# Latent attention: one value product per head, with a bank and a 64-row copy of its own, in place of one per pair of heads

### Which function is being tuned?

```python
for blk in range(s // Q_BLOCK):
    q0 = blk * Q_BLOCK
    kend = q0 + Q_BLOCK
    scores = jnp.einsum('bqhd,bkhd->bhqk', q[:, q0:kend], k[:, :kend]).astype(jnp.float32) * scale
    causal = (q0 + jnp.arange(Q_BLOCK))[:, None] >= jnp.arange(kend)[None, :]
    scores = jnp.where(causal, scores, -jnp.inf)
    probs = jax.nn.softmax(scores, axis=-1).astype(v.dtype)
    outs.append(jnp.einsum('bhqk,bkhd->bqhd', probs, v[:, :kend]))
return jnp.concatenate(outs, axis=1).reshape(bsz, s, MLA_W)
```

### What was edited?

Each head's product is a job of its own (mo0 to mo7 in place of mo0 to mo3), issued three units behind the head's last scores, with a bank of its own. Of that bank only the head's 64 rows are written, and DVE copies these 64 rows to the same place as before, behind the third unit of the next head. ACT's wait before it overwrites a half of PTs is for the product of the head that last used this half.

```diff
-def ends_pair(unit):
-    return unit[0] % 2 == 1 and unit[1] == NT - 1
+def ends_head(unit):
+    return unit[1] == NT - 1
+
+def head_rows(h):
+    return slice(64 * (h % 2), 64 * (h % 2) + 64)
...
-        if n > AHEAD and ends_pair(units[n - AHEAD - 1]):
-            a.append(f"mo{units[n - AHEAD - 1][0] // 2}")
+        if n > AHEAD and ends_head(units[n - AHEAD - 1]):
+            a.append(f"mo{units[n - AHEAD - 1][0]}")
...
-                job = f"mo{h // 2}"
-                pe.e.wait_ge(*pe.emptied(job))
-                ps = bank_of(job)
-                for hh in (h - 1, h):
-                    pe.e.wait_ge(*pe.taken(f"mt{hh}_{NT - 1}"))
-                    pt = PTs[hh % 2]
-                    for j in range(NT):
-                        i = mm(ps[64 * (hh % 2):64 * (hh % 2) + 64, j * P:T], VT1[:, j, hh * 64:hh * 64 + 64],
-                               pt[:, j, j * P:T], start=j == 0, stop=j == NT - 1)
-                i.then_inc(pe.fills(job), 1)
+                pe.e.wait_ge(*pe.emptied(f"mo{h}"))
+                ps = bank_of(f"mo{h}")
+                pe.e.wait_ge(*pe.taken(f"mt{h}_{NT - 1}"))
+                pt = PTs[h % 2]
+                for j in range(NT):
+                    i = mm(ps[head_rows(h), j * P:T], VT1[:, j, h * 64:h * 64 + 64], pt[:, j, j * P:T], start=j == 0, stop=j == NT - 1)
+                i.then_inc(pe.fills(f"mo{h}"), 1)
...
-                if n > AHEAD and ends_pair(units1[n - AHEAD - 1]):
+                if n > AHEAD and ends_head(units1[n - AHEAD - 1]):
                     mo(units1[n - AHEAD - 1][0])
...
-                sc.e.wait_ge(*sc.taken(f"mo{c}"))
+                sc.e.wait_ge(*sc.taken(f"mo{2 * c + 1}"))
...
-                sc.e.wait_ge(*sc.filled(f"mo{(h - 2) // 2}"))
+                sc.e.wait_ge(*sc.filled(f"mo{h - 2}"))
...
-            if i_ == 2 and h % 2 == 0 and h:
-                p = h // 2 - 1
-                dv.e.wait_ge(*dv.filled(f"mo{p}"))
-                ps = bank_of(f"mo{p}")
-                V.tensor_copy(OM[p], ps[:, :]).then_inc(dv.takes(f"mo{p}"), 1)
+            if i_ == 2 and h:
+                values_out(dv, h - 1)
             if n == len(units1) - 1:
-                dv.e.wait_ge(*dv.filled("mo3"))
-                ps = bank_of("mo3")
-                V.tensor_copy(OM[3], ps[:, :]).then_inc(dv.takes("mo3"), 1)
+                values_out(dv, h)
+
+        def values_out(dv, h):
+
+            dv.e.wait_ge(*dv.filled(f"mo{h}"))
+            rows = head_rows(h)
+            V.tensor_copy(OM[h // 2][rows], bank_of(f"mo{h}")[rows, :]).then_inc(dv.takes(f"mo{h}"), 1)
```

More of the change, by code:

```diff
@@ L1314, in dve_A @@
                 mla_prob_dve(dv, n)
-            dv.e.wait_ge(*dv.taken("mo3"))
+            dv.e.wait_ge(*dv.taken(f"mo{HM - 1}"))
             dv.e.wait_ge(*dv.taken("moss"))
```

### What does the profiler show before the change?

One profiled execution on the slowest core, in us unless ns is written; L12 is line 12 of the kernel. 1 busy time (PEld: TensorE's weight loads), 2 busy tenths in 40 slices (PEclk: granted clock), 3 DMA queues, 4 the chain that ended last, 5 costly groups with the idle time before them and its releaser, 6 DMA issues.

```text
span 2361.1 us, 31167 instructions
## 1 busy us (share of the span) xinstructions
PE 2273.6 (96%) x12636; PEld 1665.9 (71%) x12636; DVE 1252.7 (53%) x2158; ACT 759.2 (32%) x1200; POOL 712.9 (30%) x331
## 2 busy tenths in 40 slices
PE   8988888999999999999999999999999999999999
PEld 3555566754444776688888888888767887888887
DVE  5664666555556417753457675110576436676600
ACT  2545222141111434332343333233544224333311
POOL 4320000020000332244444444444223444444443
PEclk9999989999999999999999999999999999999999
DMA  4242100169998532123233332223212333333322
GB/s 177 71 126 79 38 2 2 74 268 389 421 420 331 200 95 72 45 90 98 90 98 98 95 95 87 98 84 116 72 51 72 93 97 98 92 96 98 98 87 92
DMA packets 78863, 289.70 MB, mean 123 GB/s; under 512 B 7232, under 2 KB 8640, under 8 KB 78208
## 3 DMA queue, kind: packets, MB, share of 16 engines
q1 hardware_dynamic: 74656, 280.12, 34.4%
q0 software_dynamic: 1152, 4.19, 0.4%
q10 hardware_dynamic: 2912, 3.37, 0.4%
HBM read 277.90 MB, written 18.15 MB: 125 GB/s over the span
## 4 chain that ended last, share of the span: by engine, by line
PE 85%; DVE 9%; issue 3%; ACT 2%; DMA 0%; ACTq 0%; POOL 0%; DVEq 0%; SPq 0%; another core or an unknown queue 0%
PE bank L2144 12%; PE bank L2146 12%; PE bank L2145 12%; PE bank L1704 5%; PE bank L2294 3%; PE bank L2295 3%; PE bank L2296 3%; DVE arena L491 3%; PE bank L1006 2%; PE bank L1732 2%; PE bank L2129 2%; PE bank L2130 2%; PE bank L2131 2%; DVE arena L497 2%; PE bank L649 1%
## 5 line engine op out<-in xcount | busy, mean ns | idle before, releaser
L1877 POOL TENSOR_TENSOR ring_low<-ring,W_high 128x1024 fp32r<-128x1024 f32 x252 | 605.9, 2405 | 1102.8 <-ACT W_high L501 1102.8
L2144 PE MATMUL bank<-H_high,W_high 128*128 128x512 f32 x1408 | 555.0, 394 | 7.9 <-ACT arena L501 5.9
L501 ACT ACTIVATE W_high<-ring 128x1024 fp32r<-128x1024 f32 x264 | 279.9, 1060 | 857.3 <-PE bank L2146 551.8
L2146 PE MATMUL bank<-H_high,ring_low 128*128 128x512 f32 x1408 | 548.2, 389 | 0.0
L2145 PE MATMUL bank<-H_low,W_high 128*128 128x512 f32 x1408 | 548.1, 389 | 0.0
L2144 PEld LDWEIGHTS bank<-H_high,W_high 128*128 128x128 f32 x1408 | 264.3, 188 | 77.8 <-issue 23.2
L2145 PEld LDWEIGHTS bank<-H_low,W_high 128*128 128x128 f32 x1408 | 264.3, 188 | 55.5 <-issue 1.9
L2146 PEld LDWEIGHTS bank<-H_high,ring_low 128*128 128x128 f32 x1408 | 264.3, 188 | 55.3
L491 DVE TENSOR_TENSOR arena<-bank,root 128x512 f32<-128x512 f32 x116 | 79.7, 688 | 292.4 <-PE bank L2146 292.2
L501 ACT ACTIVATE arena<-bank 128x512 f32<-128x512 f32 (+5 forms) x189 | 81.5, 449 | 283.1 <-PE bank L970 73.2
L497 DVE SCALAR_TENSOR_TENSOR arena<-arena 128x512 f32<-128x512 f32 (+2 forms) x64 | 118.0, 1844 | 99.0 <-ACT arena L505 98.4
(11 more groups left out here) (297 smaller groups left out, 3402.4 us busy)
## 6 DMA issues: line engine op xcount, KB each, us to landing
ring<-in_stream SPq DMA_DIRECT2D x287, 512.0 KB, 3.6
arena<-in_stream SPq DMA_DIRECT2D x22, 2048.0 KB, 20.4
arena<-in_stream SPq DMA_DIRECT2D x18, 1024.0 KB, 17.4
ring<-in_stream SPq DMA_DIRECT2D x5, 2048.0 KB, 17.9
H<-in_stream SPq DMA_DIRECT2D x5, 2048.0 KB, 22.5
sorted_x<-in_zero_row SPq DMA_DIRECT2D x4, 2048.0 KB, 12.9
arena<-sorted_x SPq DMA_DIRECT2D x15, 512.0 KB, 19.3
cst<-in_stream SPq DMA_DIRECT2D x7, 1024.0 KB, 18.5
```

The source lines that it names most:

```text
L501: return S.activation(o, i, f)
L1877: return G.tensor_tensor(ring_low[:, slot, :], ring[:, slot, :], W_high[:, s % 2, :].bitcast(F32), ALU.subtract)
L2144: mm(ps[:, :], wh[:, k, :], H_high[:, k, :], start=k == 0, stop=False)
L2146: i = mm(ps[:, :], wl[:, k, :], H_high[:, k, :], start=False, stop=k == KD - 1)
```

### How long did it take before?

| | us |
|---|---|
| median of 3 runs | 2357.76 |
| lowest and highest | 2348.43, 2365.8 |
| the profiled execution's own time | 2362.92 |
| its span | 2361.1 |

### Faster or slower?

| | before | after |
|---|---|---|
| median us, 22 runs each | 2357.53 | 2365.62 |
| lowest and highest | 2348.43, 2365.91 | 2361.67, 2371.04 |
| span of the profiled execution | 2361.1 | 2364.2 |
| first scores of the attention | 132.6 | 132.1 |
| last scores of the attention | 217.8 | 225.4 |

The last four rows are starts, in us of the profiled executions' spans; so the units begin at 132.6 us and not at the 145 us given above.

What follows compares the result with a forecast made beforehand. PE, with 7.0 us of holes waiting for DVE and ACT, was taken to limit the latent attention. Terms -3 - 2.5 + 1.5 = -4 us gave 2353.5 us, within 2345 to 2362, with chance 0.96 of within 1%.

Steps and rivals of the forecast that it cites:

- 3 us of PE's waits closed: Latent attention: DVE and ACT get new scores sooner, closing 3 of PE's 7.0 us of waits for them.
- 2.5 us won at the end of the attention: Attention's tail: head 6's product leaves it, saving 1.6 to 4 us depending on the clock; 2.5 taken.
- 1.5 us lost to further copies and bank waits: Attention: four more 0.68 us DVE copies and two more bank waits of PE for ACT cost 1.5 us on the path.
- Column counts of PE do not change: Value products on PE: splitting pairs leaves the columns processed unchanged; no cost was entered for it.
- head 7 alone meets the low clock: Attention's tail: case where only head 7's product runs at the low clock, saving 1.6 us; otherwise 4 us.
- Nearly all beside PE: Attention: the four further DVE copies, 0.68 us each, were to run nearly all alongside PE's work.
- The forecast's own way to a slower kernel: Attention: PE's columns alone set the stretch, nothing closes, copies and bank waits cost +4.3 us, giving 2362; no separate chance given.

### Why was the prediction wrong?

Forecast were 2353.5 us within 2345 to 2362, a gain of 4 us, added up from 3 us of PE's waits closed, 2.5 us won at the end of the attention and 1.5 us lost to further copies and bank waits; measured were 2365.6 us, a loss of 0.3% (ratio 1.0029, interval 1.0017 to 1.0040). Direction and range both missed.

**The main cause.** The value product of each head is on the chain that sets the attention's end, and split in time it needs more of PE for the same columns. Issued behind its partner, the odd head's product overlaps on PE with the end of the even head's, as the two write different 64 rows: 3.76 us on the chain for both at the full clock, 3.86 us with the gap between them. Issued alone, each takes 2.30 us, 4.60 us for two. Over the four pairs the chain of waits has 20.2 us of products after and 17.3 us before (17.7 with the gaps). The test that isolates it keeps every product at its new place with its own bank, and lets the matmuls of one head write the two 64-row halves in turn: a product then takes 1.43 us, and the kernel 2359.94 us, ratio 1.0006 (0.9993 to 1.0019, which meets the change's interval only at its end), in spite of one more DVE operation for each head. It was also seen from both sides at the pair's old place: the two heads' matmuls in turn take 2.31 us, and the kernel gets faster than before (ratio 0.9984, 0.9970 to 0.9998); both heads in the same 64 rows take 4.45 us.

The executions of one kernel vary with their mean granted clock, so the clearest comparison is between those with the same mean, 0.988: before took 2359.2 us (average of 7), the change 2363.8 us (10), and the change with overlap inside each head's product 2359.6 us (4). At an equal clock the change costs 4.6 us, and the overlap given back takes 4.2 of them away.

The Trainium skill, "TensorE: Matmul & The Clock Gate", section "Why this matters for your kernels", says that small-M matmuls whose outputs land in distinct column groups run together. The chains here agree for outputs of 64 rows: 2.31 us for two heads, 2.30 us for one.

**"Column counts of PE do not change", so the product's price on PE was put at nothing.** The counts held, and were wrongly taken for "PE's time does not change". The trace of before already showed the first head's eight records in 2.30 us and six of its partner's in 1.46 us at the full clock; the forecast added them up to 3.9 us for the pair and took each head's product as half as long. It took 2.30 us. This is the step that failed first. It is worth 2.9 us of chain, or 2.4 us with the gaps.

**ACT's 11.6 us of waits for a pair's product would shrink and close 3 of PE's 7.0 us of holes.** The waits went, but the holes (PE's own waits for DVE and ACT) stayed: PE waits 6.0 us for DVE (before 5.6) and 2.1 us for ACT (1.4). ACT was off the path, and its wait was worth nothing.

**Head 6's product leaves the tail behind the last scores, 2.5 us.** From the last head's full-width scores to the sum of squares it did get shorter, from 11.6 us to 9.9 us; this is 1.7 us, where 1.6 were forecast for the case that head 7 alone meets the low clock. But head 6's product now stands ahead of those scores: from the scores before to these it takes 3.45 us in place of 0.76 us. Together the end became 1.0 us longer. The forecast counted where the product left and not where it went. With heads 6 and 7 together again and the rest split, the kernel took 2363.34 us, not slower than with all split.

**Four copies and two bank waits, 1.5 us on the path.** The mechanism was right and the size about so: the chain has 1.96 us of copies after and 0.68 us before, 1.3 us more. PE has one further bank wait of 0.76 us, behind head 0's product; it does not come on top, as by the starts of the scores head 0's copy and this wait together cost 0.6 us. The timeline of after shows the wait, and how the copy of head 6 gets into the tail, between a multiplication by DVE and the reciprocal of the last unit:

```profile
161.86 0.55 PE L735 MATMUL bank<-matrices,arena 128*128 128x128 f32 x3 [0.76 <-ACT arena L506]
...
228.24 0.42 DVE L499 TENSOR_SCALAR arena<-arena,small 128x384 f32<-128x384 f32 x1
228.58 0.68 DVE L1377 COPY arena<-bank 64x512 f32<-64x512 f32 x1
...
229.18 0.15 DVE L1366 RECIPROCAL small<-small 128x1 f32<-128x1 f32 x1
```

Half as many rows do not make it shorter: 0.68 us for 64x512 as for 128x512. "Nearly all beside PE" was too hopeful: with every copy made twice the ratio rose from 1.0029 to 1.0053, and from 2363.8 us to 2370.0 us among the executions at 0.988, though 1.6 us of that was a collision with POOL.

**The forecast's own way to a slower kernel**, in which no wait closes and all four copies and both bank waits fall on the path (+4.3 us, 2362 us), named the right direction but not the main cause: the lost overlap is not in it, and copies and bank waits cost about 1.3 us and not 4.3.

**What stays open.** In the profiled executions the stage grew by 6.4 us. By the starts of the scores, the steps with the products of the first three pairs account for 2.4 us, head 0's copy and bank wait for 0.6 us and the end for 1.0 us. Another 1.6 us is one step with a lower clock: from 200 to 210 us the granted clock was 0.87 after and 1.00 before, and the step from one unit's scores to the next took 4.5 us in place of 2.9. A window at 0.83 stood there in three more runs with a bank for each head, but in two others with a bank for each head it was 1.00. The last 0.8 us are small differences that no run explains. In the medians the change costs 6.8 us, but 4.6 us at an equal clock; the rest goes with the clock, whose mean was 0.9870 over 22 executions of the change and 0.9884 over 52 of before. From before's own executions (13.8 us between 0.985 and 0.992) an estimate for these 0.0014 is 2.8 us. With overlap inside each head's product the mean was 0.9882. Whether the change brings the lower clock about was not settled.

### What carries over to other kernels?

When a block of small matmuls is split or moved, take its price from rows of the block alone and of the block behind its neighbour: equal column counts can hide an overlap, here 3.76 us for two against 2.30 us for one. Before separating small products that write different partitions of a bank, try the opposite: issue them in turn (2.31 us for two here). An engine's long wait is worth closing only if the chain passes through that engine, and work that leaves a tail has to be counted again where it goes. Differences of a few us show more clearly between executions with the same mean granted clock.

### What did the runs show of the hardware?

- Two series of matmuls with 64 output rows each, into rows 0 to 63 and 64 to 127, run on PE at the same time when their matmuls are issued in turn (2.31 us for both, in one bank, as long as one series alone). When one series follows the other, only their ends overlap, in one bank or in two (3.76 us); into the same rows they take 4.45 us.
- An operation of DVE can be held until one of POOL ends. In the changed kernel a TENSOR_SCALAR of 128x256, 0.35 us elsewhere, started at 166.52 and took 1.75 us, to 168.27; POOL's TENSOR_TENSOR ran from 165.74 for 2.37 us, to 168.11:

```profile
165.74 2.37 POOL L1842 TENSOR_TENSOR ring_low<-ring,ring_low 128x1024 fp32r<-128x1024 f32 x1
...
166.52 1.75 DVE L499 TENSOR_SCALAR arena<-arena,small 128x256 f32<-128x256 f32 x1
```

  The Trainium skill, "SBUF — State Buffer", section "Who interferes with whom", says that a tensor_scalar in a two-port mode shares a port pair with GpSimd and waits until the other's instruction is through. These rows agree as to the wait; in which mode the operation ran they do not show. Here it fell beside head 1's product, and cost nothing that the scores show: they followed as fast as for the next pairs.
